# The modulation matrix's columns: from the v stage to the mixer's output product

## The diff under test

The v stage takes no ada units. The u and z stage takes those that the v stage had (blocks 20 to 27), the output product those that the u and z stage's second half had (blocks 28 to 31, four ada units in each of its eight blocks). SyncE's loop is split in three: both kinds, weight units alone through the v stage, both kinds again. The two units of zeros are gone.

```diff
-ADA_UNITS = ADA_BLOCKS * 8 + 2
-ADA0 = {..., "in_b": 10, "out_b": 18, "in_v": 20, "in_uz": 24}
+ADA_UNITS = ADA_BLOCKS * 8
+ADA0 = {..., "in_b": 10, "out_b": 18, "in_uz": 20, "out_g": 28}
...
-            n0, pairs = n0 + 4, (ADA_UNITS - m0) // 2
-            with Loop(sp, pairs) as j:
+            n0 += 4
+
+            def load_both(n0, m0, pairs):
+                with Loop(sp, pairs) as j:
+                    for i in range(2):
+                        load_unit(n0 + i, 2, j)
+                        load_ada(m0 + i, 2, j)
+                return n0 + 2 * pairs, m0 + 2 * pairs
+
+            n0, m0 = load_both(n0, m0, (UNIT0["in_v"] + 2 - n0) // 2)
+            with Loop(sp, (UNIT0["in_uz"] - UNIT0["in_v"]) // 2) as j:
                 for i in range(2):
                     load_unit(n0 + i, 2, j)
-                    load_ada(m0 + i, 2, j)
-            n0 += 2 * pairs
+            n0, m0 = load_both(UNIT0["in_uz"] + 2, m0, (ADA_UNITS - m0) // 2)
...
             def splits(name, b, us=0, j=0, units_of=4, ada=None, ms=8, then=None, skip=0):
...
-                    if ada is not None:
+                    if ada is not None and ada + 2 + q < ADA_UNITS:
                         add_ada(ada + 2 + q, ms, j)
...
             def add_out(half, b):
...
-                after("out_g", n)
+                after("out_g", n, ada=8 * ADA0["out_g"] + 4 * n,
+                      then={1: lambda: take_ada(ADA0["out_g"] + n // 2, 0)} if n % 2 else None)
...
             def in_v(j, first):
                 for b in range(2):
-                    par, ps = after("in_v", b, us=8, j=j, ada=8 * ADA0["in_v"] + 4 * b, skip=2 * first * (b == 0),
-                                    then={1: lambda: take_ada(ADA0["in_v"], j=j)} if b else None)
+                    par, ps = after("in_v", b, us=8, j=j, skip=2 * first * (b == 0))
```

More of the change, by code:

```diff
@@ L129 @@
 ADA_BLOCKS = (3 * D + 2 * D + 3 * D) // NB
-ADA_UNITS = ADA_BLOCKS * 8 + 2
-ADA0 = {"in_a": 0, "out_a": 4, "kv": 6, "in_b": 10, "out_b": 18, "in_v": 20, "in_uz": 24}
+ADA_UNITS = ADA_BLOCKS * 8
+ADA0 = {"in_a": 0, "out_a": 4, "kv": 6, "in_b": 10, "out_b": 18, "in_uz": 20, "out_g": 28}
 VECTORS = [("norm_a", 16), ("scale_a", 16), ("norm_kv", 16), ("norm_b", 16),
@@ L335, in _ @@
             sp.dma_start(mask[:], masks).then_inc(mask_in, 16)
-            n0, pairs = n0 + 4, (ADA_UNITS - m0) // 2
-            with Loop(sp, pairs) as j:
+            n0 += 4
[7 more added lines that the diff above has]
+            with Loop(sp, (UNIT0["in_uz"] - UNIT0["in_v"]) // 2) as j:
                 for i in range(2):
                     load_unit(n0 + i, 2, j)
-                    load_ada(m0 + i, 2, j)
-            n0 += 2 * pairs
+            n0, m0 = load_both(UNIT0["in_uz"] + 2, m0, (ADA_UNITS - m0) // 2)
+            assert m0 == ADA_UNITS
             sp.dma_start(mask[:, 0:640], rope_2).then_inc(mask_in, 16)
@@ L2005 @@
            for w in (a["ada_w_2"][0], a["kv_ada_w_2"], a["ada_w_2"][1])]
-    ada.append(np.zeros_like(ada[0][:2]))
     columns = [a[n] for n in ("norm_a", "scale_a", "norm_kv", "norm_b")]
```

## What the kernel has to compute

```python
def ada_mod(c, w, b):
    return (jax.nn.silu(c) @ w + b)[:, None, :]

# gmlp_mixer
u, v, z = jnp.split(h @ w_in, 3, axis=-1)        # w_in: 2048 x 12288
u = jax.nn.gelu(u)
v = layer_norm(jax.nn.gelu(v), ln_g, ln_b)
mixed = jnp.einsum('gts,bnsgc->bntgc', ws, vc) + b_s...
y = u * mixed.reshape(B, S, GM_WIDTH) * jax.nn.silu(z)
return y @ w_out                                  # w_out: 4096 x 2048

# second_block, layer 0, then what comes after it
x = x + gate0 * gmlp_mixer(rms_norm(x, g0) * (1 + scale0) + shift0)
h_kv = rms_norm(x, kv_norm_g) * (1 + kv_scale) + kv_shift
# layer 1 takes shift1, scale1, gate1
```

## Where the time went without the edit

| | before |
|---|---|
| measured, median of 3 | 2275.22 us (2267.05 to 2276.25) |
| profiled execution | 2269.55 us |
| its span in the profile | 2267.9 us |
| TensorE matmul busy | 2130.2 us (94%) |
| VectorE busy | 1566.9 us (69%) |
| ScalarE busy | 1084.6 us (48%) |
| mean granted TensorE clock | 0.976 |
| HBM traffic | 523.29 MB, mean 231 GB/s |

### Profiler output for the unedited kernel

The page is one execution under the profiler, slowest core; times in us unless marked ns, Lnnn a source line. Parts: engine busy times, 40 slices in busy tenths (PEclk is TensorE's granted clock), DMA queues, the critical chain, the costliest instruction groups (busy, mean ns, idle before and its releaser), DMA issues. The chain is left out here.

```text
span 2267.9 us, 31371 instructions
## 1 busy us (share of the span) xinstructions
PE 2130.2 (94%) x9730; PEld 1751.9 (77%) x9730; DVE 1566.9 (69%) x2498; ACT 1084.6 (48%) x1627; POOL 11.3 (0%) x24
## 2 busy tenths in 40 slices
PE   6999989999999999979699999999999979999988
PEld 5888767887887878758587777888888868777766
DVE  5666667776788797876666677777866565555544
ACT  5444445443454444333534454544444365867632
POOL 0000000000000000000000000000000000000000
PEclk9999999999999999989799999999999989999999
DMA  7787787877776767647488888888865536534343
GB/s 279 283 282 244 230 278 242 275 273 264 272 254 230 252 228 242 224 168 250 146 278 284 287 281 283 283 288 295 283 220 176 195 128 235 167 130 130 111 133 127
DMA packets 143134, 523.29 MB, mean 231 GB/s; under 512 B 15920, under 2 KB 16048, under 8 KB 142032
## 3 DMA queue, kind: packets, MB, share of 16 engines
q1 hardware_dynamic: 140624, 510.66, 66.4%
q0 software_dynamic: 1888, 7.41, 0.9%
q10 hardware_dynamic: 544, 4.19, 0.5%
HBM read 518.00 MB, written 4.19 MB: 230 GB/s over the span
## 5 line engine op out<-in xcount | busy, mean ns | idle before, releaser
L792 ACT ACTIVATE w_hi<-raw 128x1024 fp32r<-128x1024 f32 (+1 forms) x704 | 732.8, 1048 | 962.3 <-PE bank L413 600.0
L1268 DVE TENSOR_TENSOR w_lo<-raw,w_hi 128x1024 fp32r<-128x1024 f32 (+1 forms) x704 | 826.9, 1206 | 189.1 <-ACT w_hi L792 188.6
L413 PE MATMUL bank<-w_hi,xa_hi 128*128 128x512 f32 x1952 | 775.1, 397 | 11.1 <-DVE w_lo L1268 7.2
L413 PE MATMUL bank<-w_lo,xa_hi 128*128 128x512 f32 x1952 | 764.1, 391 | 0.0
L413 PE MATMUL bank<-w_hi,xa_lo 128*128 128x512 f32 x1952 | 764.0, 391 | 0.0
L413 PEld LDWEIGHTS bank<-w_hi,xa_hi 128*128 128x128 f32 x1952 | 369.0, 189 | 97.6 <-DVE w_lo L1268 12.7
L413 PEld LDWEIGHTS bank<-w_hi,xa_lo 128*128 128x128 f32 x1952 | 368.8, 189 | 78.1
L413 PEld LDWEIGHTS bank<-w_lo,xa_hi 128*128 128x128 f32 x1952 | 369.0, 189 | 74.4
L413 PE MATMUL bank<-w_hi,xb_hi 128*128 128x512 f32 (+2 forms) x864 | 338.3, 392 | 13.1 <-DVE rbuf L1405 3.7
L413 PE MATMUL bank<-w_lo,xb_hi 128*128 128x512 f32 (+2 forms) x864 | 330.9, 383 | 0.0
L413 PE MATMUL bank<-w_hi,xb_lo 128*128 128x512 f32 (+2 forms) x864 | 330.6, 383 | 0.0
(11 more groups left out here) (190 smaller groups left out, 1194.0 us busy)
## 6 DMA issues: line engine op xcount, KB each, us to landing
raw<-units SPq DMA_DIRECT2D x704, 512.0 KB, 5.3
ada_raw<-ada_units SPq DMA_DIRECT2D x258, 512.0 KB, 6.8
rows<-ln_rows POOLq DMA_DIRECT2D x8, 512.0 KB, 5.1
res<-x SPq DMA_DIRECT2D x2, 1024.0 KB, 6.2
held<-res ACTq DMA_DIRECT2D x1, 2048.0 KB, 12.8
res<-held ACTq DMA_DIRECT2D x1, 2048.0 KB, 7.4
out<-res SPq DMA_DIRECT2D x4, 512.0 KB, 5.7
silu_row<-c_row POOLq DMA_DIRECT2D x1, 1024.0 KB, 8.4
```

The source lines that it names most:

```text
L413: last = pe.matmul(ps[t][:, 0:cols], l, r, start=c == 0 and k == 0, stop=c == CPU * units_of - 1 and k == 2)
L792: act.activation(half_of(w_hi, n0, i), half_of(raw, n0, i), ACT.Copy).then_inc(hi_done, 1)
L1268: dve.tensor_tensor(half_of(w_lo, n0, i), half_of(raw, n0, i), half_of(w_hi, n0, i), ALU.subtract)\
```

## On the chip

Change in run time: -0.26%.

| | before | changed |
|---|---|---|
| median of 15 runs | 2270.18 us (2263.24 to 2276.25) | 2263.01 us (2258.54 to 2269.59) |
| ratio, 95% interval | 1 | 0.9974 (0.9964 to 0.9984) |
| profiled execution, its span | 2269.55, 2267.9 us | 2265.75, 2264.1 us |
| TensorE busy, mean granted clock | 2130.2 us, 0.976 | 2130.8 us, 0.976 |
| HBM traffic | 523.29 MB | 522.24 MB |

The change takes about 5.9 us off (0.26%; the interval says 3.6 to 8.2 us). It is faster, by less than half a per cent. The medians of the two sets of 15 runs stand 7.2 us apart; the ratio with its interval is the measure used here. The three runs that the prediction started from had a median of 2275.22 us; over 15 runs the kernel before stands at 2270.18 us.

What follows compares the result with a forecast made beforehand. The prediction took TensorE to bound the kernel on both sides, with transfers adding 0.20 us per unit in the v stage. -6.4 + 2.8 = -3.6 us gave 2271.6 us; it predicted 2271 us, range 2262 to 2280 us.

Steps and rivals of the forecast that it cites:

- too little to stand out: Whole kernel: 3.6 us or 0.16% less, while the three runs before spread over 9 us; within 0.5% had chance 0.82.
- TensorE bounds both sides, the v stage not quite: TensorE always busy in the output product, 5.44 us per weight unit; small gaps in the v stage, 5.64 us per unit.
- The 0.20 us more per unit is the transfers: v stage: 5.64 against 5.44 us per unit, put down to transfers at 290 GB/s, with ScalarE and VectorE waiting for DMA.
- 32 x 0.20 = 6.4 us less in the v stage: v stage: taking out its 32 ada units brings its weight units to 5.44 us, 6.4 us less.
- The u and z stage carries as many as before: u and z stage: same number of ada units, only others; no term in the sum.
- 14 ada units at 0.20 us cost 2.8 us in the output product's second half: Output product's second half: units take 5.44 us again, so 14 ada units add 0.20 us each, 2.8 us.
- The first half, forecast as free: Output product's first half: 5.88 us per unit, about 268 GB/s, below what v sustains, so transfers should hide; VectorE's work fits.
- VectorE hands over the first split after a block late, 2287 us: Output product: 1.5 us at eight boundaries, 0.2 us for 30 units, less 6.4: 12 us more; slower by over 0.5%: 0.07.

## Looking back

### Why the prediction held in its number and failed in its steps

The forecast was 2271 us (its sum was 3.6 us less than the 2275.22 us that were known), within half a per cent; 2263.01 us was measured against 2270.18 us, 0.26% less by the ratio, about 5.9 us. The range of 2262 to 2280 us holds it, near its lower end, since the kernel before itself came out 5 us lower over 15 runs. The forecast called the change too little to stand out; over 15 runs a side it does.

**The main cause of the gain**: in the v stage VectorE had each ada unit in its queue ahead of the split of a weight unit. Work and waits for the ada unit's landing filled VectorE's queue (102.7 us of work and 46.2 us of waits in 150 us); its splits fell behind TensorE until the lead (how long a low half is ready before TensorE can use it) was used up, and the late splits freed the raw buffers late. Without ada units there, TensorE's v stage is 2.8 us shorter (203.75 to 200.93 us) and the u and z stage 2.6 us (370.36 to 367.76 us). That the order is what cost is shown: with only the split put ahead of the ada unit in the v stage, all loads and all work kept, the kernel took 0.9961 of the time before (0.9946 to 0.9976), 8.9 us less (5.4 to 12.3), about as much as the whole change gives (3.6 to 8.2). Work and wait cost only together: with 64 of each ada unit's 1024 columns loaded and all of VectorE's work kept, the kernel took 7.9 us less, and with all columns loaded and waited for but 64 of them worked on, 7.7 us less.

**"TensorE bounds both sides, the v stage not quite": right.** In the output product it was never idle for want of weights, before or after; in the v stage of before, seven halves came late, by 2.8 us in all.

**"The 0.20 us more per unit is the transfers": wrong, and this is the step that failed.** It rested on ScalarE's wait for a DMA and on 290 GB/s in the window. With the order exchanged the queues moved 290 GB/s over the whole stretch with TensorE always busy, and ScalarE's wait for the DMA fell from 78.3 to 2.0 us. The wait named the last event, the landing; the landing was late in the main because the request was: on average a weight load was issued 12.9 us before TensorE began its half in the kernel before and 16.4 us with the order exchanged, while from issue to landing it took 5.7 and 5.3 us. The trace of before had a sign of it: in its u and z stage, from 1410 to 1650 us, the queues moved 288 GB/s while TensorE was busy for 240.00 of 240 us.

```profile
1410.00:1650.00 240.00, 240.00 (x1067) 198.47 (x1066) 185.04 (x253) 114.63 (x122) 5.35 (x10) 1.00 0.82 288
```

**"32 x 0.20 = 6.4 us less in the v stage": near the total, by luck, and in the wrong place.** The 5.64 us per unit were spacings of VectorE's instructions, not of TensorE's. VectorE slipped by 0.20 us per unit, and the lead hid the first of it: TensorE lost 2.8 us in the v stage. The rest was handed on to the u and z stage, which began with its lead spent. That 2.8 and 2.6 us come to 5.4 us, near 6.4, is luck: nothing in the forecast's cause, slow transfers in the v stage, makes the next stage shorter.

**"The u and z stage carries as many as before", taken as no change: wrong.** It gained 2.6 us in the two traces, because it begins with a lead of 5.8 us instead of one of 2.1 us that is gone by its second unit. The 3.5 us of delays in its units 2 to 7 went, and later ones, 2.9 us before and 3.8 us after, gave some back. The later ones move about: in the kernel that drops the ada units of the output product, and is the same up to there, the stage took 366.2 us and not 367.8. So the 2.6 us, from one trace of each kernel, is uncertain by some microseconds; the 2.8 us of the v stage came out within 0.2 us in the traces of all five kernels that change that stage.

**"14 ada units at 0.20 us cost 2.8 us in the output product's second half": this is the term that was mis-sized; it cost 0.01 us.** VectorE does slip there, at 5.63 us per unit in the rows shown, and the lead falls from 5.4 us at the 18th of the product's 32 units to 1.2 us at the last; the stretch ends before the lead does, so TensorE loses nothing. With no ada units at all in the output product TensorE's time for it was 182.88 us, with them 182.89 us. The first half, forecast as free, was free.

**"VectorE hands over the first split after a block late, 2287 us": didn't happen.** Throughout the output product of the changed kernel the low halves were ready about 1.2 us or more before TensorE needed them.

So the forecast missed by 2.3 us: with 2.8 us of cost taken out of it, -6.4 us stands beside the measured -5.9 us (-3.6 to -8.2). It is the number alone that agrees; the cause that the 6.4 us stood for was not there.

### What to carry to other kernels

Where a producer is slower than its consumer by a little, the cost is the slip less the lead at the start, and what is left of the lead goes to the next stage (unless the consumer pauses between the two, as after the output product here); price a stretch by the consumer's own clock and by the lead at its two ends, not by a rate per unit. When the wait rows name a DMA, ask whether it was slow or was asked for late: look whether its buffer's release hangs on an engine that stands before something else in its queue. An optional operand that may land late belongs behind the work that others wait for; here that one exchange of statements, in one stage, was worth about as much as moving the load to other stages (8.9 and 5.9 us less, with intervals that overlap). The u and z stage of the changed kernel still has the ada unit ahead of the split and 3.8 us of late halves; the exchange was not tried there.

### What the runs showed that was not expected

- The queues sustained 290 to 292 GB/s for 150 us with the consumer never dry; over the same 150 us of the kernel before they moved 280 GB/s while engines waited for them.
- VectorE's waits for landings, with a split standing behind them, came to 46.6 us in 168 us and cost nothing once its work on an ada unit took about 0.25 us instead of 1.25, and the full work cost nothing once the waits were gone. Either alone was inside the slack; the two together weren't.
